# A three-block transformer kernel on one core: one more query product ahead of the first normalisation, latent sums in other PSUM banks, roundings moved

**Profile.** How to read it: one execution, slowest core, us unless ns; L and a number is a source line. 1 busy time by engine, 2 the same in 40 slices (tenths; PEclk the granted TensorE clock), 3 DMA queues, 4 the chain that set the end, 5 groups by cost and what they waited for, 6 DMA issues and landing times.

```text
span 2488.1 us, 27238 instructions
## 1 busy us (share of the span) xinstructions
PE 2361.8 (95%) x10316; PEld 1862.2 (75%) x10316; DVE 1322.2 (53%) x2098; ACT 1050.4 (42%) x1684; POOL 624.6 (25%) x346
## 2 busy tenths in 40 slices
PE   5889998999999999997889999999989999999999
PEld 3657786778888887675677888887666677888887
DVE  3667376244444434566747545346477756444455
ACT  4444267343323344454445423235445555323234
POOL 5332345540000055332222000005544440000022
PEclk8999999999999999998999999999999999999999
DMA  4111222333223332111012333332211112333231
GB/s 137 43 34 51 79 83 77 110 95 109 93 91 109 102 99 76 40 60 34 18 54 76 102 97 102 96 99 77 85 51 52 60 55 82 102 99 96 93 101 69
DMA packets 56721, 198.29 MB, mean 80 GB/s; under 512 B 6416, under 2 KB 6928, under 8 KB 56592
## 3 DMA queue, kind: packets, MB, share of 16 engines
q1 hardware_dynamic: 55296, 194.28, 24.9%
q10 hardware_dynamic: 1296, 2.27, 0.3%
HBM read 194.43 MB, written 2.10 MB: 79 GB/s over the span
## 4 chain that ended last, share of the span: by engine, by line
PE 72%; DVE 14%; ACT 8%; issue 3%; POOL 2%; DMA 0%; DVEq 0%; ACTq 0%; POOLq 0%
PE bank L1244 23%; PE bank L1245 23%; PE bank L1246 23%; DVE stats_sb L1767 2%; PE bank L1250 2%; DVE pt_lo L1591 1%; POOL w_lo L1902 1%; ACT t_tiles L1439 1%; ACT w_hi L1389 1%; DVE t_tiles L1776 1%; ACT pt_hi L1414 1%; DVE w_hi L1568 1%; DVE t_tiles L1647 1%; POOL m_tiles L1944 1%; PE bank L1290 1%
## 5 line engine op out<-in xcount | busy, mean ns | idle before, releaser
L1244 PE MATMUL bank<-a_hi,w_hi 128*128 128x512 f32 x1512 | 616.5, 408 | 27.3 <-POOL a_lo L1931 15.0
L1245 PE MATMUL bank<-a_lo,w_hi 128*128 128x512 f32 x1512 | 595.6, 394 | 0.0
L1246 PE MATMUL bank<-a_hi,w_lo 128*128 128x512 f32 x1512 | 595.3, 394 | 0.0
L1244 PE MATMUL bank<-h_hi,w_hi 128*128 128x512 f32 x1296 | 517.5, 399 | 6.5 <-DVE h_lo L1832 3.5
L1902 POOL TENSOR_TENSOR w_lo<-w_raw,w_hi 128x1024 fp32r<-128x1024 f32 x163 | 391.0, 2403 | 486.1 <-ACT w_hi L1389 428.8
L1245 PE MATMUL bank<-h_lo,w_hi 128*128 128x512 f32 x1296 | 506.5, 391 | 0.0
L1246 PE MATMUL bank<-h_hi,w_lo 128*128 128x512 f32 x1296 | 506.4, 391 | 0.0
L1389 ACT ACTIVATE w_hi<-w_raw 128x1024 fp32r<-128x1024 f32 x336 | 352.3, 1051 | 316.2 <-PE bank L1246 306.0
L1572 DVE TENSOR_TENSOR w_lo<-w_raw,w_hi 128x1024 fp32r<-128x1024 f32 x196 | 244.7, 1249 | 231.9 <-ACT w_hi L1389 231.9
L1244 PEld LDWEIGHTS bank<-a_hi,w_hi 128*128 128x128 f32 x1512 | 288.1, 191 | 103.0 <-issue 40.3
L1246 PEld LDWEIGHTS bank<-a_hi,w_lo 128*128 128x128 f32 x1512 | 287.6, 190 | 61.6
(11 more groups left out here) (291 smaller groups left out, 2692.6 us busy)
## 6 DMA issues: line engine op xcount, KB each, us to landing
w_raw<-in_weights SPq DMA_DIRECT2D x359, 512.0 KB, 3.5
x_resid<-in_x ACTq DMA_DIRECT2D x8, 256.0 KB, 9.3
out<-x_resid SPq DMA_DIRECT2D x8, 256.0 KB, 2.0
m_tiles<-in_p SPq DMA_DIRECT2D x6, 256.0 KB, 3.6
mats<-in_mats SPq DMA_DIRECT2D x1, 320.0 KB, 8.0
cos_sb<-in_rope SPq DMA_DIRECT2D x1, 256.0 KB, 8.7
sin_sb<-in_rope SPq DMA_DIRECT2D x1, 256.0 KB, 9.4
t_tiles<-in_positions SPq DMA_DIRECT2D x1, 256.0 KB, 3.7
```

What stands on the lines that cost most here:

```text
L1244: pe.matmul(out, w_parts[0], x_parts[0], start=start, stop=False)
L1245: pe.matmul(out, w_parts[0], x_parts[1], start=False, stop=False)
L1246: return pe.matmul(out, w_parts[1], x_parts[0], start=False, stop=stop)
```

**Starting point.**

| what | before |
|---|---|
| median of 3 runs | 2488.51 us (2488.31 to 2489.47) |
| profiled execution, its own time | 2489.44 us |
| its span | 2488.1 us |
| PE busy | 2361.8 us (95%) |
| DVE busy | 1322.2 us (53%) |
| ACT busy | 1050.4 us (42%) |
| POOL busy | 624.6 us (25%) |
| chain that ended last | PE 72%, DVE 14%, ACT 8%, issue 3%, POOL 2% |

**Computes.**

```python
def _rmsnorm(t, g):
    y = t * lax.rsqrt(jnp.mean(t * t, axis=-1, keepdims=True) + NORM_EPS)
    return y * g
...
# first block
h = _rmsnorm(x, g_mix[l])
z = h @ w_in[l]
x_rnn, g_rnn, q, k, v, gate_a, gate_b = jnp.split(z, SPLIT_IDX, axis=-1)
...
# _sliding_window_attention
q = _rope(_rmsnorm(q.reshape(B, S, N_Q_HEADS, HEAD_DIM), q_gain), cos, sin)
k = _rope(_rmsnorm(k.reshape(B, S, N_KV_HEADS, HEAD_DIM), k_gain), cos, sin)
...
# mixer_ab, its latent heads
cq = rms_norm(h[..., o3:o4], q_norm, RMS_EPS)
qb = (cq @ w_q_up).reshape(B, S, B_HEADS, B_NOPE + B_ROPE)
ckv = rms_norm(h[..., o4:o5], kv_norm, RMS_EPS)
kv = (ckv @ w_kv_up).reshape(B, S, B_HEADS, B_NOPE + B_V)
```

**Patch.** It does four things. (1) In the first stage three products (k0, q0, q1, 24 product tiles, in banks 0, 1 and 3) are planned ahead of the first normalisation, whose sums now come behind 22 tiles; the head norms of these three are spread over the products behind, and in both groups the scale comes one tile after a head's norm, and the rounding of the rotated head two tiles after its rotation. (2) The low parts of the weight chunks of this stage are made by DVE, the first three of them between the gains. (3) In the latent stage the two sums use the products' banks 0 and 1 in place of 5 and 6, and each latent head's roundings come one step later. (4) Where the turns (transposes of the probabilities) of the first head of either later attention are woven in, they begin later (0.3 in place of 0.12 and 0.03), and the first rotated pair's low parts go to DVE.

```diff
+    p.add("rest_by", arg="dve")
     p.add("logs")
...
-    p.later(10, norm_finish)
+    p.later(22, norm_finish)
...
-            p.split(dst_op, dst_i, dst_home, s1, (("rot_add", *key),), dst_free)
+            p.split(dst_op, dst_i, dst_home, s1, (("rot_add", *key),), dst_free, lo=lo)
...
     def qkv_first(g):
...
-        if g == 0:
-            banks = {("k", 0): p.bank(0, 2, evac("k", 0)), ("q", 0): p.bank(0, 2, evac("q", 0))}
-            yield from p.products([("w_k", "w_k", g, banks["k", 0]), ("w_q", "w_q", 4 * g, banks["q", 0])], "mix", ALL_K, a)
...
-                           p.next_of("rot1", t[4:6]))
-                p.later(2, scale)
-                p.later(4, turn)
-            p.later(5 if (kind, j) == ("q", 0) else 2, norm)
+                           p.next_of("rot1", t[4:6]), wait=2)
+                p.later(1, scale)
+                p.later(6 if g == 0 else 4, turn)
+            p.later(at, norm)
+
+        todo = [("k", 0)] + [("q", j) for j in range(4)] + [("v", 0)]
+        if g == 0:
+            banks = [(b, p.this_bank(b, ("qkv_in", g, *todo[i]))) for i, b in enumerate((0, 1, 3))]
+            jobs = [("w_" + kind, "w_" + kind, j, got) for (kind, j), got in zip(todo, banks)]
+            yield from p.products(jobs[:2], "mix", ALL_K, a)
+            yield from p.products(jobs[2:], "mix", ALL_K, a)
+            for (kind, j), (b, _), s in zip(todo, banks, m):
+                evacuate(kind, j, b, s)
+            for i, ((kind, j), s) in enumerate(zip(todo[:3], m)):
+                if i == 0:
+                    head_norm(kind, j, s, 1)
+                else:
+                    p.later(4 * i - 2, lambda kind=kind, j=j, s=s: head_norm(kind, j, s, 2))
+            p.turn["qkv"] = 2
+            yield
+            todo = todo[3:]
...
     p.flush()
+    p.add("rest_by", arg="pool")
     weave((qkv_first(1), 6 * KT), (window_attention(0), window_steps))
...
-                    "swap_rot", s0, s1(), (0, 2) if n else (5, 7), 2 if n else 0))
+                    "swap_rot", s0, s1(), (0, 2) if n else (5, 7), 2 if n else 0, "pool" if n else "dve"))
...
-        q_mom.root(p.bank(5, 7, ("rstd", "q_lat")), 1.0 / Q_LORA, RMS_EPS, frees=(("q_up_in", 7),), over=B_DIM, step=m[6])
+        q_mom.root(p.bank(0, 2, ("rstd", "q_lat")), 1.0 / Q_LORA, RMS_EPS, frees=(("q_up_in", 7),), over=B_DIM, step=m[6])
...
-        kv_mom.root(p.bank(5, 7, ("rstd", "kv_lat")), 1.0 / KV_LORA, RMS_EPS, frees=(("kv_up_in", 7),), step=m[6])
+        kv_mom.root(p.bank(0, 2, ("rstd", "kv_lat")), 1.0 / KV_LORA, RMS_EPS, frees=(("kv_up_in", 7),), step=m[6])
...
         p.add("kv_up", hh, n=hh, bank=got[0], buf=s2, before=p.take(s2, ("hi", "lat_k", hh), ("lo", "lat_k", hh)))
+        yield
...
-        weave((part, steps), (softmax, 4), (values, 8, 0.12 if turns < n_a else 0.05))
+        weave((part, steps), (softmax, 4), (values, 8, 0.3 if turns == 0 else 0.12 if turns < n_a else 0.05))
...
-              (in_turn(diff_values(vals) if 0 <= vals < C_HEADS else None, diff_turns(turns) if 0 <= turns < C_HEADS else None), 8, 0.03))
+              (in_turn(diff_values(vals) if 0 <= vals < C_HEADS else None, diff_turns(turns) if 0 <= turns < C_HEADS else None), 8, 0.3 if turns == 0 else 0.03))
...
@@ scalar_program @@
-            elif s.kind == "gain" and s.key[0] == "mix" and s.n in (0, 4):
-                if chunk[0] == s.n // 4:
+            elif s.kind == "gain" and s.key[0] == "mix" and s.n in (0, 3, 6):
+                if chunk[0] == s.n // 3:
...
@@ vector_program @@
                 dve.tensor_scalar(ap(s.buf), x_sb[:, k, :], col(gain, k), None, ALU.mult).then_inc(*up("dve_value", "gain", norm, k))
+                if norm == "mix" and k in (0, 3, 6):
+                    rest(k // 3)
+                    chunk[0] = k // 3 + 1
...
@@ pool_program @@
-            elif s.kind == "gain" and s.key[0] == "mix" and s.n in (0, 4):
-                if events.writing:
-                    rest(s.n // 4)
-                else:
-                    up("w_rest", "w_lo", s.n // 4)
-                chunk[0] = s.n // 4 + 1
```

More of the change, by code:

```diff
@@ L357, in make_plan, with rotate @@
         norm_square(k)
-    p.later(10, norm_finish)
+    p.later(22, norm_finish)
     p.add("constants")
-    def rotate(key, src, src_after, dst_op, dst_i, dst_home, dst_free, matrix, s0, s1, first_bank=(0, 2), wait=0):
+    def rotate(key, src, src_after, dst_op, dst_i, dst_home, dst_free, matrix, s0, s1, first_bank=(0, 2), wait=0, lo="pool"):
         b, before = p.bank(*first_bank, ("rot_add", *key))
@@ L384, in qkv_first, with evacuate, head_norm @@
     def qkv_first(g):
-        banks = {}
-        def evac(kind, j):
-            return ("qkv_in", g, kind, j)
-        if g == 0:
-            banks = {("k", 0): p.bank(0, 2, evac("k", 0)), ("q", 0): p.bank(0, 2, evac("q", 0))}
-            yield from p.products([("w_k", "w_k", g, banks["k", 0]), ("w_q", "w_q", 4 * g, banks["q", 0])], "mix", ALL_K, a)
[L393 to L396, removed]
-            else:
[L398 to L405, removed]
+        def evacuate(kind, j, bank, s):
+            p.add("qkv_in", g, kind, j, bank=bank, buf=s, before=p.take(s), before_bank=(("tile", "w_" + kind, 4 * g + j if kind == "q" else g),))
+        def head_norm(kind, j, s, at):
             head = (g, kind, j)
@@ L408, in qkv_first, with norm @@
             mom.square(s, (("qkv_in", *head),), None)
-            def norm(mom=mom, s=s, kind=kind, j=j, head=head):
+            def norm():
                 got = (2, p.this_bank(2, ("rstd" if kind == "k" else "log", mom.norm)))
@@ L421, in turn @@
                     rotate(head, s, (("head_scaled", *head),), dst[0], dst[1], dst[2], free, "swap_half", m[6],
-                           p.next_of("rot1", t[4:6]))
-                p.later(2, scale)
-                p.later(4, turn)
-            p.later(5 if (kind, j) == ("q", 0) else 2, norm)
+                           p.next_of("rot1", t[4:6]), wait=2)
[18 more added lines that the diff above has]
+            todo = todo[3:]
+        for kind, j in todo:
+            nt = 4 * g + j if kind == "q" else g
+            got = p.bank(0, 2, ("qkv_in", g, kind, j))
+            yield from p.products([("w_" + kind, "w_" + kind, nt, got)], "mix", ALL_K, a)
+            s = p.next_of("qkv", m[0:3]) if kind != "v" else m[7]
+            evacuate(kind, j, got[0], s)
+            if kind == "v":
+                p.free[s] = (("qkv_in", g, kind, j),)
+            else:
+                head_norm(kind, j, s, 2)
             yield
@@ L863, in make_plan @@
         elif slot < n_a + 1 + B_HEADS:
-            part, steps = qkv_latent(slot - n_a - 1), 2 * head_steps
+            part, steps = qkv_latent(slot - n_a - 1), 2 * head_steps + 1
             if slot == n_a + 1:
-                part, steps = first_latent(), 2 * head_steps + 4
+                part, steps = first_latent(), 2 * head_steps + 5
         elif slot == n_a + 1 + B_HEADS:
@@ L1558, in vector_program, with rest @@
         chunk = [0]
+        def rest(x):
+            hi, lo = slot(slot_of[x])
+            q.wait_ge(("load_w", x), ("w_hi", x))
+            dve.tensor_tensor(lo, raw[:, x % RAW_SLOTS, :], f32(hi), ALU.subtract).then_inc(*up("w_rest_dve", "w_lo", x))
         def round_until(c):
@@ L1569, in round_until @@
                 if rester.get(x, "pool") == "dve":
-                    hi, lo = slot(slot_of[x])
-                    q.wait_ge(("load_w", x), ("w_hi", x))
-                    dve.tensor_tensor(lo, raw[:, x % RAW_SLOTS, :], f32(hi), ALU.subtract).then_inc(*up("w_rest_dve", "w_lo", x))
+                    rest(x)
                 chunk[0] += 1
```

**Estimate beforehand.** PE was taken to set the end where the change acts, each idle microsecond on the path. Front about -11 us, latent stage -4 and mixture start perhaps -1 gave -16 us: 2472.5 us, range 2464 to 2483 us.

**Effect.** Faster: a run takes 0.96% less time than it did.

The changed kernel took 2465.83 us (median of 4 runs, 2463.67 to 2467.08) beside 2488.99 us before (2488.31 to 2489.83): a ratio of 0.9904, 95% interval 0.989 to 0.9918, or 23.2 us less. 2472.5 us had been forecast, 2464 to 2483.

The account below looks back on a forecast made before the run.

Parts of the forecast that it names:

- The sums' wait of 8.1 us: First stage: PE's 8.1 us wait for POOL's accumulated squares before the first sums goes, filled by eight query product tiles.
- Some 3 us of idle time between the heads: First stage, 20 to 60 us: head norms spread wider return some 3 of PE's 5.8 us idle.
- 3 us by the clock: First stage: a busy PE keeps its clock, so 11.66 us of work at 0.74 becomes 8.6 us, 3 us less.
- 1 us at the start: Kernel start: PE's first wait of 12.0 us shortens by an estimated 1 us, POOL no longer making the first low part.
- 4 us given back: First stage: PE waits for the root after its 24 tiles and DVE carries more, costing 4 us.
- 11 us in the front: First stage: net forecast of its gains and the time given back, about -11 us.
- First low parts by VectorE: Kernel start: POOL no longer makes the first low part ahead of the first activation's, shortening PE's first wait by 1 us.
- Latent sums in the products' banks: Latent stage: bank waits of 5.0 and 2.7 us go, half returning as the next product's bank wait: -4 us.
- Later turns at the start of the mixture: Start of the mixture: later turns take perhaps 1 us off the 9.2 us waited for the probabilities' low parts.
- The strongest way to slower: First and latent stages: DVE's in-order queue starves PE, latent products wait for a root-held bank; 2495 us, slower 0.04.

**Why the prediction was right, and where its sum was off.**

The forecast was 16 us less, 2472.5 us in 2464 to 2483 us; measured were 23.2 us less, 2465.83 us. Direction and main mechanism were right. That the time still fell into the range, near its lower end, is in part luck: two errors of the sum worked against each other. In the profiles the front up to the last gate product gave 9.3 us for the 11 forecast, the latent stage nothing for 4, the start of the mixture 3.5 for 1, and the last attention, for which nothing had been forecast, 9.8. The main cause of the measured outcome is that PE no longer idles for 8.1 us at the first norm's sums: with only these sums put back behind 10 product tiles the kernel took 2475.3 us, 9.5 us of the 23.2. The second cause, which the forecast left out, is the start of the last attention: with only the turns of its first head put back to their early place it took 2473.9 us, 8.1 us more. Effects of single edits need not add up (the four that cost something add to 26.9 us), since each wait also moves what comes behind it.

- **The sums' wait of 8.1 us goes.** Right: it is 0.5 us, and it came back as 10.1 us when the sums were put back. Eight product tiles of the second query fill the time in which ACT squares and POOL accumulates; the sums run at 30.9 us instead of 30.0, at about the same moment, as forecast.
- **Some 3 us of idle time between the heads, 3 us by the clock, 1 us at the start, 4 us given back: 11 us in the front.** Right as a sum, not term by term. The first 157 matmuls took 64 us instead of 75; 3.9 us of that is busy time saved by the clock (0.91 to 1.00), 1.4 us the earlier start (10.6 instead of 12.0 us). Of the 7.1 us of idle time saved the sums' wait and the earlier start are already 9.0, so the 3 us between the heads and the 4 us given back come to a net loss of 1.9 us, where a loss of 1 had been forecast. The 3 us by the clock came from a wrong reading: 11.66 us of work were taken as running at 0.74, but that figure is an average over the stretch with its idle time. The matmuls that ran slowly in it are the four sums (3.75 us, 1.96 at the full clock) and the first few behind them, most others took 0.39 to 0.40 us. And it did not last: up to the last gate product PE was busy 215.0 us instead of 214.2. A further 1.5 us of the lead were given back in the second group's banded attention. The Trainium skill ("TensorE: Matmul & The Clock Gate", What's actually happening) says that the throttled state is the default and activity releases it; this trace agrees: in the stretch with the 8.1 us of idleness the clock was 0.74 and the sums behind it ran slowly, and it was 1.00 where the idleness had been filled.
- **First low parts by VectorE, priced at 1 us.** Too small. With POOL making the low parts of the stage's weights again the kernel took 2470.6 us, 4.8 us more; its profile was 4.2 us behind at the first gate product, of which 0.5 was left at the end. A chunk's subtraction takes 2403 ns on POOL and 1249 ns on DVE, and POOL also makes low parts of the activations, so not only the first product waits (11.9 instead of 10.6 us) but a later one too (2.2 us). The Trainium skill ("GPSIMD Engine Reference", Elementwise — side-by-side cycle accounting) gives 1.96 for this ratio with two inputs; 2403 / 1249 is 1.92, so the trace agrees.
- **Latent sums in the products' banks, 4 us.** This step failed. The forecast took bank waits of 5.0 and 2.7 us off the sum and gave half back; both waits did go, and all of it came back: the turns' waits for low parts of the probabilities grew from 9.2 to 16.8 us. Lead into the stage 12.8 us, out of it 12.6 us. With the banks put back alone the kernel took 2466.4 us, with the later roundings undone alone 2467.1 us, both level with 2465.8. DVE, busy 16.6 to 17.6 of 20 us behind the last latent product in all four variants, fits as the reason: the releaser of every one of these waits is an operation in its queue. But its load alone does not set the stage's length: with one of the two latent edits undone DVE had nearly the same work (142.5 to 145.0 us in the stage), and the profile was some 3 us shorter from the last latent product to the layer norm (199.3 and 199.9 us against 202.7). No run lightened DVE there. So it is shown that the two edits together gained nothing, and the reason is argued.
- **Later turns at the start of the mixture, 1 us.** Too small, and taken off the wrong waits: the 9.2 us for low parts of the probabilities all lie behind 1100 us, in the latent stage. The gain was 3.5 us and came between the first product of the mixture and the first latent product (136.7 us before, 133.1 after). PE's waits there fell only from 5.8 to 4.6 us, and its busy time from 130.9 to 128.6 us, with the clock (0.96 to 0.99). The low parts of the first rotated pair, which also moved to DVE, do not show there: with them on POOL again this part took 134.3 us, within the 131.5 to 134.6 of five other profiles. That leaves the later start of the turns, which no run undid there by itself.
- **Start of the last attention, not in the sum at all.** This is the term that was missing, 8.5 us by the two traces up to its first values and 1.3 us behind. Some 3 us of the 8.5 may be chance: two other kernels whose code there is the changed kernel's own took 513.8 and 514.0 us from the layer norm to the first values instead of 511.0, with the clock lost behind the first scores. The two waits that stood there before, 3.9 us of turns for scaled probabilities and 4.1 us of scores for a low part made by POOL, were in the trace. Both were edited, and only the mixture's twin of the edit was priced. With the low parts of the first rotated pair on POOL again in both attentions the kernel took 2470.4 us, 4.5 us more.

Why a wait of 3.9 us cost 8.1 us: behind it the clock goes to its lower level for some us, and a matmul takes 0.63 instead of 0.39 us. In the run with the early turns 212 matmuls were done in the 60 us around them at a clock of 0.91, against 246 at 1.00. Its profile puts some 5 us on the turns, and some 3 us on the clock behind the first scores' wait, which the edit leaves as it was. Why 1.2 us more of waiting cost 4.5 us is not shown: the clock also fell in kernels with the shorter wait.

The strongest way to slower, DVE holding weights' low parts behind evacuations that wait for the root so that PE starves at each chunk, did not happen: the longest wait of the front for a weight chunk was 0.6 us.

**What to carry to other kernels.**

When an engine with a fixed order waits for a chain elsewhere, put work that does not depend on the chain ahead of the wait; price the wait and also the slow matmuls behind it. A stretch's granted clock is an average over its idle time too, so take the price from how long the matmuls behind the wait last. List the waits of every stage that the diff touches, also where it changes a single constant: here putting back one start value cost 8.1 us, and putting back the place of the sums 9.5. A bank wait whose releaser sits in the queue of a crowded engine moves when the bank changes; ask whether that engine gets less to do before counting it.

**What the runs showed of the hardware.**

The same short wait does not always cost the same. Behind a wait of 2.9 us at the first scores of the last attention the changed kernel's profile kept the full clock (1.00 over the 60 us there). The kernel that differs only in the latent sums' banks showed 0.94 in the 60 us that hold the same wait, and took 513.8 us instead of 511.0 from the layer norm to the first values; the one that differs only in the latent roundings showed 0.97 and took 514.0. The first scores in the changed kernel, and in the kernel with the early turns (start, us for both matmuls, the wait before them):

```profile
1763.60 0.50 PE L1363 MATMUL bank<-qk_hi 64*128 64x512 f32 x2 [2.87 <-DVE qk_lo L1609]
1764.22 0.80 PE L1363 MATMUL bank<-qk_hi 64*128 64x512 f32 x2 [2.88 <-DVE qk_lo L1609]
```

Such differences are of the size of the 2 to 7 us between runs of one kernel. The Trainium skill ("TensorE: Matmul & The Clock Gate", What's actually happening) says that the number of slow matmuls at a kernel's start varies from run to run of the same kernel. No run here shows that count for one kernel twice; the mean granted clock of four runs of the kernel with the early turns was 0.981, 0.986, 0.984 and 0.984.

A stretch's clock can also miss slow matmuls. The row of the first 64 us after reads 1.00, yet the first products, behind 10.6 us without work, took 0.63 us each, like this one:

```profile
11.15 0.63 PE L1260 MATMUL bank<-a_lo,w_hi 128*128 128x512 f32 x1
```
